# Hybrid encoder layer on eight cores: in-place weight rings, with the low parts split by VectorE and the output slices by GpSimd

## The edit

A slice is now loaded into the place of its low part, the high part goes to a ring of 9, and the low part is written over the loaded slice in a ring of 17. x is loaded into the place of its own low part, all eight blocks of it, so it has no stage. VectorE computes the low parts of all input slices. GpSimd no longer takes part there: it splits (both parts) the first 21 of the 32 output slices, eight of them before the attention and one in each of its first 13 units; ScalarE and VectorE split the last 11. The sum of squares of each token comes from x loaded a second time, by rows, and squared with an accumulated sum on ScalarE, in place of squares of the transposed x added up on VectorE and summed after eight transposes. The constants are loaded by SyncE's queue instead of ScalarE's, and the items of the second pass are normalised in another order and at other steps.

```diff
-RING = 9
+HI_RING, LO_RING = 9, 17
...
-STAGES = 6
...
+RING_PAIRS, HT_PAIRS, KB_PAIRS, VB_PAIRS = (HI_RING + LO_RING) // 2, 4, 2, 2
+LO_ONLY = (LO_RING - HI_RING) // 2
+PAIRS = RING_PAIRS + HT_PAIRS + KB_PAIRS + VB_PAIRS
+IN_HT, IN_KB, IN_VB = RING_PAIRS, RING_PAIRS + HT_PAIRS, RING_PAIRS + HT_PAIRS + KB_PAIRS
+assert S_OUT > LO_RING and (LO_RING - HI_RING) % 2 == 0
+LO_CELLS = LO_RING + PAIRS - RING_PAIRS
...
-EARLY = RING - 3
-PREFETCH = {u: EARLY + i for i, u in enumerate((0, 1, 2, 4, 5, 6))}
...
-LO_DVE = {0} | {s for s in range(S_RAW, NS) if (s - S_OUT) % 2 == 1}
...
+EARLY = 8
+LATE = 30
...
+def in_pair(n):
+    return S_OUT - LO_RING + 2 * n + 1 if n < LO_ONLY else S_OUT - RING_PAIRS + n
...
+def by_pool(s):
+    return S_OUT <= s < S_OUT + PAIRS
...
+ITEM_ORDER = (0, 6, 7, 1, 2, 3, 4, 5, 8, 9)
+SUM_STEP = (0, 1, 2, 4, 5, 6, 8, 10)
+SQUARE_STEP = 3
...
-        ring = alloc(ctx, "w_ring", [P, RING, 2, 512], F32R)
-        stage = alloc(ctx, "w_stage", [P, STAGES, 512])
+        hi_ring = alloc(ctx, "w_high", [P, HI_RING, 512], F32R)
+        with ExitStack() as st:
+            lo_ring_in = alloc(st, "w_loaded", [P, LO_RING, 512])
+        lo_ring = alloc(ctx, "w_low", [P, LO_RING, 512], F32R)
...
-            xst = alloc(st, "x_stage", [P, 2, SEQ])
-            xsq = alloc(st, "x_squares", [P, 2, SEQ])
-            xacc = alloc(st, "x_sum", [P, SEQ])
+            raw = alloc(st, "raw", [P, 8, 512])
+            xn = alloc(st, "x_rows", [P, 2, D_MODEL])
...
+            hT_in = alloc(st, "hT_loaded", [P, KT, 2 * SEQ + HD])
...
+        def low_free(eng, s):
             n = s - S_OUT
-            if s < RING:
-                return
-            if n < RING:
-                wait_used(eng, s - RING)
-            elif n < RING_OUT:
+            if n < 0:
+                if s >= LO_RING:
+                    wait_used(eng, s - LO_RING)
+            elif n < RING_PAIRS:
+                wait_used(eng, in_pair(n))
+            elif n < IN_KB:
                 eng.wait_ge(acc_ready, ACC_OUT)
-            else:
-                wait_used(eng, s - RING_OUT)
-        def stage_free(eng, s):
-            m = s - S_RAW
-            if m < 0:
-                if s >= STAGES:
-                    wait_split(eng, s - STAGES)
-            elif m < RAW_HT:
-                eng.wait_ge(acc_ready, ACC_OUT)
-            elif m < RAW_EARLY:
+            elif n < IN_VB:
                 eng.wait_ge(s_ready, NB)
-            elif m < RAW_EARLY + STAGES:
-                wait_split(eng, S_RAW + m - RAW_EARLY - STAGES)
-            elif m < RAW:
+            elif n < PAIRS:
                 eng.wait_ge(pv_done, NB)
             else:
-                wait_split(eng, s - RAW)
-        def stage_in(eng, s):
-            at, before = stage_slot(s)
-            eng.wait_ge(w_in_s[at], 16 * (before + 1))
+                wait_used(eng, s - PAIRS)
...
+        def slices_of(step):
+            if step < KT - 2:
+                return range(3 * (KT + step + 2), 3 * (KT + step + 3))
+            return range(6 * KT + min(2 * (step - KT + 2), step - KT + 4),
+                         6 * KT + min(2 * (step - KT + 3), step - KT + 5, KT))
...
-                stage_free(sp, s)
-                sp.dma_start(staged(s), weights[w][0, k * P:(k + 1) * P, c0:c0 + n])\
-                    .then_inc(w_in_s[stage_slot(s)[0]], 16)
+                low_free(sp, s)
+                sp.dma_start(loaded(s), weights[w][0, k * P:(k + 1) * P, c0:c0 + n])\
+                    .then_inc(w_in_s[lo_cell(s)], 16)
+            def load_rows(m):
+                if m >= 2:
+                    sp.wait_ge(xn_sq, m - 1)
+                sp.dma_start(xn[:, m % 2, :], x_rows[m * P:(m + 1) * P, :]).then_inc(xn_in[m % 2], 16)
+            constants = [(ident[:, :], ident_c, ident_in), (relb, rel_bias, bias_in),
+                         (onehot_in[:, :], onehot_c, bias_in), (strip_s[:, :], mask_c, bias_in)]
+            constants += [(gains[:, i, :], g[0].partition_broadcast(P), tables_in)
+                          for i, g in enumerate((qn_a, kn_a, qn_b, kn_b))]
+            constants += [(cs[:, i], c.rearrange("(m p) d -> p m d", p=P), tables_in)
+                          for i, c in enumerate((cos_c, sin_c))]
             for k in range(KT):
-                if k >= 2:
-                    sp.wait_ge(x_lo, k)
-                    sp.wait_ge(x_sq, k - 1)
                 if k == 0:
                     for c in range(2):
-                        sp.dma_start(xst[:, 0, 512 * c:512 * c + 512], xT[0:P, 512 * c:512 * c + 512])\
+                        sp.dma_start(x_raw(0, 512 * c, 512 * c + 512), xT[0:P, 512 * c:512 * c + 512])\
                             .then_inc(x_first[c], 16)
                         if c == 0:
                             load_slice(0)
                 else:
-                    sp.dma_start(xst[:, k % 2, :], xT[k * P:(k + 1) * P, :]).then_inc(x_in[k % 2], 16)
+                    sp.dma_start(x_raw(k, 0, SEQ), xT[k * P:(k + 1) * P, :]).then_inc(x_in[k], 16)
                 for s in range(max(3 * k, 1), 3 * k + 3):
                     load_slice(s)
-            for s in range(3 * KT, S_OUT + RING):
+                if 2 <= k < 5:
+                    for dst, src, arrived in constants[4 * (k - 2):4 * (k - 1)]:
+                        sp.dma_start(dst, src).then_inc(arrived, 16)
+                if k == 5:
+                    load_rows(0)
+                if k >= 5:
+                    load_rows(k - 4)
...
-            def lo_slice(s):
-                if s in LO_DVE:
-                    return
-                w = SLICES[s][3]
-                gp.wait_ge(w_hi, hi_count(s))
-                slot = ring_slot(s)
-                gp.tensor_tensor(slot[:, 1, 0:w], staged(s), slot[:, 0, 0:w].bitcast(F32),
-                                 ALU.subtract).then_inc(w_lo_pool, 1)
             def split_slice(s):
-                stage_in(gp, s)
-                slot_free(gp, s)
-                slot = ring_slot(s)
-                link(gp.tensor_copy(slot[:, 0], staged(s)))
-                gp.tensor_tensor(slot[:, 1], staged(s), slot[:, 0].bitcast(F32), ALU.subtract).then_inc(w_lo_pool, 1)
+                slice_in(gp, s)
+                link(gp.tensor_copy(high(s), loaded(s)))
+                gp.tensor_tensor(low(s), loaded(s), high(s).bitcast(F32), ALU.subtract).then_inc(w_lo_pool, 1)
...
-            for s in range(S_OUT + EARLY):
-                if s == 3 * KT:
-                    gp.wait_ge(bias_in, 48)
-                    gp.tensor_copy(onehot[:, :], onehot_in[:, :]).then_inc(onehot_set, 1)
-                lo_slice(s)
+            gp.wait_ge(bias_in, 48)
+            gp.tensor_copy(onehot[:, :], onehot_in[:, :]).then_inc(onehot_set, 1)
+            for s in range(S_OUT, S_OUT + EARLY):
+                split_slice(s)
...
-                if u in PREFETCH:
-                    split_slice(S_OUT + PREFETCH[u])
+                if EARLY + u < PAIRS:
+                    split_slice(S_OUT + EARLY + u)
...
-            for s in range(S_RAW, NS):
-                lo_slice(s)
...
+            def square_rows(m):
+                act.wait_ge(xn_in[m % 2], 16 * (m // 2 + 1))
+                rows = xn[:, m % 2, :]
+                act.activation(rows, rows, ACT.Square, accum_out=msx[:, m:m + 1]).then_inc(xn_sq, 1)
...
-                if k >= 2:
-                    act.wait_ge(x_add, k - 1)
-                act.activation(xsq[:, k % 2, :], xst[:, k % 2, :], ACT.Square).then_inc(x_sq, 1)
-                for dst, src, arrived in constants[2 * (k - 1):2 * k] if k else ():
-                    act.dma_start(dst, src).then_inc(arrived, 16)
-            for s in range(3 * KT, 3 * KT + 3):
+                if k >= SQUARE_STEP:
+                    square_rows(k - SQUARE_STEP)
...
-                dv.wait_ge(w_hi, hi_count(s))
-                slot = ring_slot(s)
-                dv.tensor_tensor(slot[:, 1, 0:w], staged(s), slot[:, 0, 0:w].bitcast(F32),
-                                 ALU.subtract).then_inc(w_lo_dve, 1)
+                dv.wait_ge(w_hi, split_count(s))
+                dv.tensor_tensor(low(s), loaded(s), high(s).bitcast(F32), ALU.subtract).then_inc(w_lo_dve, 1)
...
-                dv.wait_ge(x_sq, k + 1)
-                if k == 0:
-                    dv.tensor_copy(xacc[:, :], xsq[:, 0, :]).then_inc(x_add, 1)
-                else:
-                    dv.wait_ge(x_add, k)
-                    dv.tensor_tensor(xacc[:, :], xacc[:, :], xsq[:, k % 2, :], ALU.add).then_inc(x_add, 1)
+                for s in range(max(3 * k, 1), 3 * k + 3):
+                    lo_slice(s)
+                if k == 5:
+                    tables()
...
+            def row_stats(part, c0, c1):
+                dv.wait_ge(xn_sq, min(c1, MT))
+                if c1 > MT:
+                    link(dv.tensor_copy(msx[0:HD, MT:], msx[P - HD:, MT - 1:MT]))
+                link(dv.tensor_scalar(msx[:, c0:c1], msx[:, c0:c1], 1.0 / D_MODEL, EPS, ALU.mult, ALU.add))
```

(102 more changed lines are left out.)

259 lines of the change are left out of this document (117 added, 142 removed).

## The program it belongs to

```python
h = rms_norm(x, ln_g)
qa, ka, va, ga, qb, kb, vb, gb = split(h @ w_in)              # (1024, 3072)
qa, ka = rms_norm(qa, qn_a) * scale, rms_norm(ka, kn_a)       # 8 heads of 64
ya = mixture_of_dilations(qa, ka, va, rel_bias)               # banded attention
qb = rope(rms_norm(qb, qn_b)) * scale                         # 8 heads
kb = rope(rms_norm(kb, kn_b))                                 # 2 key heads
yb = gqa_dense_blocks(qb, kb, vb)                             # dense attention
x = x + concat(ya * silu(ga), yb * silu(gb)) @ w_out
return x + (p @ w_ple) * sigmoid(x @ w_pgate)
```

## The kernel as it stood

| | |
|---|---|
| time, median of 3 runs | 236.0 us (234.97 to 236.7) |
| the profiled execution | 235.0 us; span of its slowest core 233.2 us |
| spans of the eight cores | 226.1 to 233.2 us |
| granted TensorE clock, die 0 and die 1 | 0.962 and 0.958 |
| busy: TensorE, VectorE, ScalarE, GpSimd | 198.3, 165.2, 142.8, 137.5 us |
| read from HBM, mean rate | 31.58 MB, 138 GB/s |
| shares of the chain of waits | TensorE 38%, GpSimd 18%, DMA 14%, VectorE 12%, ScalarE 8% |

### One profiled run, no edit

The page is one execution under the profiler, slowest core; times in us unless marked ns, Lnnn a source line. Parts: engine busy times, 40 slices in busy tenths (PEclk is TensorE's granted clock), DMA queues, the critical chain, the costliest instruction groups (busy, mean ns, idle before and its releaser), DMA issues.

```text
span 233.2 us, 3164 instructions; the slowest of 8 cores (226.1 to 233.2 us)
## 1 busy us (share of the span) xinstructions
PE 198.3 (85%) x1069; PEld 165.1 (71%) x1069; DVE 165.2 (71%) x224; ACT 142.8 (61%) x265; POOL 137.5 (59%) x121
## 2 busy tenths in 40 slices
PE   6299996289449999999999649999998899989784
PEld 3277775168238988888868438888997899867583
DVE  4458443289975477887788982869888696499982
ACT  2486362476213687664999024848988698596830
POOL 0079949199920579985077944215586441489970
PEclk9679999859967999999999959999999999999999
DMA  3975678885530326666023461003999893019002
GB/s 53 288 254 180 180 206 217 248 241 156 169 93 1 77 72 196 182 184 160 24 80 101 122 188 50 3 0 51 276 266 182 158 317 121 0 27 302 33 5 85
DMA packets 24783, 32.35 MB, mean 139 GB/s; under 512 B 5744, under 2 KB 12528, under 8 KB 24768
## 3 DMA queue, kind: packets, MB, share of 16 engines
q1 hardware_dynamic: 20784, 31.31, 47.2%
q10 hardware_dynamic: 3984, 0.85, 2.1%
HBM read 31.58 MB, written 0.57 MB: 138 GB/s over the span
## 4 chain that ended last, share of the span: by engine, by line
PE 38%; POOL 18%; DMA 14%; DVE 12%; ACT 8%; issue 7%; SPq 1%; POOLq 1%; ACTq 0%; DVEq 0%
POOL w_ring L557 10%; PE ps L1104 9%; PE ps L1105 8%; PE ps L1106 8%; DMA x_stage<-xT_d 8%; DMA w_stage<-w_in_d 7%; PE ps L1281 3%; PE ps L1266 2%; DVE tab_k L867 2%; ACT w_ring L633 2%; PE ps L1208 2%; DVE tab_q L866 2%; POOL w_ring L565 1%; POOL ring_ht L557 1%; POOL OT L572 1%
## 5 line engine op out<-in xcount | busy, mean ns | idle before, releaser
L557 POOL TENSOR_TENSOR w_ring<-w_stage,w_ring 128x512 fp32r<-128x512 f32 (+1 forms) x63 | 94.1, 1523 | 54.7 <-ACT w_ring L633 54.6
L1104 PE MATMUL ps<-w_ring,hT 128*128 128x512 f32 (+1 forms) x171 | 64.7, 378 | 14.4 <-POOL w_ring L557 7.7
L1105 PE MATMUL ps<-w_ring,hT 128*128 128x512 f32 (+1 forms) x171 | 62.4, 365 | 0.0
L1106 PE MATMUL ps<-w_ring,hT 128*128 128x512 f32 (+1 forms) x171 | 62.3, 364 | 0.0
L1104 PEld LDWEIGHTS ps<-w_ring,hT 128*128 128x128 f32 x171 | 33.8, 198 | 22.0 <-issue 10.1
L633 ACT ACTIVATE w_ring<-w_stage 128x512 fp32r<-128x512 f32 (+1 forms) x65 | 35.9, 596 | 9.2 <-DMA w_stage<-w_in_d 8.9
L1106 PEld LDWEIGHTS ps<-w_ring,hT 128*128 128x128 f32 x171 | 33.5, 196 | 5.4
L1105 PEld LDWEIGHTS ps<-w_ring,hT 128*128 128x128 f32 x171 | 33.7, 197 | 4.5
L843 DVE SCALAR_TENSOR_TENSOR hT<-x_stage,small,hT 128x64 fp32r<-128x64 f32 (+2 forms) x17 | 15.9, 975 | 16.4 <-ACT hT L658 11.2
L1021 DVE TENSOR_TENSOR PT<-ps,PT 128x512 fp32r<-128x512 f32 (+1 forms) x32 | 18.4, 618 | 5.1 <-ACT PT L765 5.1
L765 ACT ACTIVATE PT<-ps 128x512 fp32r<-128x512 f32 (+1 forms) x32 | 15.8, 544 | 6.9 <-PE ps L1266 6.2
(11 more groups left out here) (182 smaller groups left out, 422.7 us busy)
## 6 DMA issues: line engine op xcount, KB each, us to landing
w_stage<-w_in_d SPq DMA_DIRECT2D x48, 256.0 KB, 4.5
x_stage<-xT_d SPq DMA_DIRECT2D x7, 512.0 KB, 9.1
w_stage<-w_out_d SPq DMA_DIRECT2D x12, 256.0 KB, 3.2
U<-strip_scratch SPq DMA_DIRECT2D x8, 216.0 KB, 5.7
w_stage<-w_pgate_d SPq DMA_DIRECT2D x6, 256.0 KB, 6.7
w_stage<-w_in_d SPq DMA_DIRECT2D x8, 128.0 KB, 2.3
U<-strip_scratch SPq DMA_DIRECT2D x8, 128.0 KB, 5.7
raw_vb<-w_pgate_d SPq DMA_DIRECT2D x4, 256.0 KB, 8.4
```

What stands on the lines that cost most here:

```text
L557: gp.tensor_tensor(slot[:, 1, 0:w], staged(s), slot[:, 0, 0:w].bitcast(F32), ALU.subtract).then_inc(w_lo_pool, 1)
L1104: pe.matmul(dst, lhs[0], rhs[0], start=first, stop=False, skip_group_check=skip)
L1105: pe.matmul(dst, lhs[1], rhs[0], start=False, stop=False, skip_group_check=skip)
L1106: return pe.matmul(dst, lhs[0], rhs[1], start=False, stop=last, skip_group_check=skip)
```

## A guess before measuring

The prediction took the first pass as bound by delivery of x and weights and the second by TensorE. It summed 236 - 16 + 3 - 4 = 219 us, range 210 to 229 with 8 chances in 10.

## Timing with the edit

New time over old: 1.078, so slower.

The changed kernel takes 254.3 us (253.5 to 263.4, 4 runs) where the kernel before takes 235.5: a ratio of 1.078, 95% interval 1.071 to 1.085. It is 18.8 us slower, not 17 us faster. In some executions, whatever the kernel, the cores of one die are granted a lower clock and the time is longer, so ratios and the times of the experiments are those of executions without that, and for the first three experiments, whose executions all had it on some cores, only stages are compared, on cores with a clock of 0.90 or more.

What follows compares the result with a forecast made beforehand.

Steps and rivals of the forecast that it cites:

- The first pass ends near 62 us, 16 us less: First pass, to about 78 us before: deep rings, without VectorE's sums and GpSimd's share, end it near 62 us.
- The two limits in that sum: First pass: TensorE needs 43 us for its matmuls; 4 MB of x and 6.3 MB of weights take some 45 us.
- the one from deep rings to no waits: First pass: deep rings replace stages of two and six blocks refilled late; part of the 16 us gain.
- The bandwidth that these loads take: First pass, in the slower case: the second load of x takes the bandwidth and leaves a gain of 2 us.
- The second pass, 3 us more: Second pass, bound by TensorE: VectorE gets 24 more low parts, about 0.6 us each, its other work shortens; 3 us more.
- The rotation keeps a busy GpSimd beside it: no change: Dense keys' rotation: GpSimd stays busy beside it, so no change in time.
- The tail, 4 us less: Tail: only 11 slices left to split, on two faster engines, but TensorE needs most of that time; 4 us less.
- The rival of the prediction: VectorE's operations don't shrink: second pass 9 us more, first gains 2, rotation ends 5 later, 248 us; slower had chance 0.06.

Runs made afterwards that it cites:

- the first three experiments: Changed kernel with tables in long pieces; with constants on ScalarE's queue; with constants and rows there. First pass ended at 70.5, 78.7, 79.3 us on full-clock cores.
- the kernel whose TensorE hardly waited: Changed kernel with squares behind the first pass and constants loaded behind the first six slices of the second pass: 247.9 us.
- the kernel with all edits: Changed kernel with late squares, late constants, GpSimd's 13 splits from unit 3 on and the dense values' low parts before slice 52's: 241.0 us, ratio 1.033.

## Afterwards

### Why the prediction was wrong

The prediction was 219 us; the changed kernel took 254.3 where the kernel before took 235.5. The main cause: the change put operations that wait for a late transfer into the middle of engines' in-order programs, ahead of work that was ready. Of the 18.0 us by which the mean span grew, the attention has 12.7, and 9.0 of them went with one edit, GpSimd's splits begun at unit 3 instead of unit 0 (attention 44.5 instead of 53.5 us). And the first pass, which was to give 16 us, gave none: it took 72.6 us instead of 71.0, and 64.2 with the squares moved behind it.

- **"The first pass ends near 62 us, 16 us less."** Wrong: 72.6 us against 71.0 before (means of the cores, by ScalarE's last copy; the prediction took its 16 us from a mark at 78 us, which is 3 to 7 us later). The two limits in that sum, 43 us of TensorE and 45 us of data at 230 GB/s, did not stand in the way. With the squares and the constants out of the pass TensorE was busy for 38.27 of 40 us, data came at 295 GB/s, and its last product started at 52.6 us on the mean of the cores. The step that failed is the one from deep rings to no waits. It treated squares as cost gone or moved, and did not ask what the square at k = 3 waits for: a row block whose load stands in SyncE's queue behind step 5's data. ScalarE waited 23.1 us for it on the slowest core, and through it VectorE and TensorE (18.7 us). With the squares and the loads of their rows behind the pass and nothing else changed, the pass ended at 64.2 us and the kernel took 245.2 us. The bandwidth that these loads take is no rival here: from 55 to 75 us of the changed kernel, with four row blocks on their way, TensorE was busy for 20.00 of 20 us.
- **The constants** stood in no term of the sum. They moved into the same queue as x and the weights, and while they stood there the rate was 23 to 68 GB/s from 24 to 31 us. With the tables in longer pieces little changed (pass end 70.6 us); with all constants issued by ScalarE it was no better (78.7 us on the four cores of full clock, 74.8 on the mean of all). With the squares out of the pass, taking the constants out too let TensorE's last product start at 52.6 instead of 60.2 us. Which of the constants is slow was not tried alone.
- **"The second pass, 3 us more"** was right: 44.8 against 41.5 us. VectorE's low part of 128x512 took 0.69 us where 0.6 was estimated, and VectorE became the limit for a stretch: from 90 to 100 us it was busy for 9.64 us and TensorE for 6.39.
- **"The rotation keeps a busy GpSimd beside it: no change."** Wrong by 4.6 us, for a reason that is not the rotation: its six operations took 6.89 us together where they had taken 10.26, as GpSimd, waiting for slices, was busy beside only part of them. TensorE waited 6.2 us at the start of that pass for the low parts of the dense values, since VectorE stood 5.67 us before slice 52's low part, waiting for ScalarE. With the values put first the pass took 33.2 us. For the rest, 2.4 us, the trace has VectorE's low parts in the path of the rotation; that was not tried alone.
- **"The tail, 4 us less"** was right: 26.9 against 31.2 us. From 212 to 222 us of the kernel before GpSimd and VectorE were busy all of 10 us and TensorE for 8.00; in the tail of the kernel after TensorE was busy for 20.00 us from 226 to 246.
- **The attention** was not in the sum: 12.7 us were put at nothing without a reason. GpSimd's 13 splits of 1.9 us each do fit in 40 us of an engine with little else to do, but that says nothing of when: the slice of unit 0 was issued at 176.9 us, behind ten bias loads, landed at 183.9, and the addition that TensorE needed came at 187.8.
- **The rival of the prediction**, slower because VectorE's operations would not shrink, named the right side and the wrong reason. They did shrink with GpSimd gone, a product of 32 columns from 1,242 to 185 ns, and the rotation's six operations of one size took from 0.68 to 1.78 us. The Trainium skill, "GPSIMD Engine Reference", section "Key points", says that GpSimd shares its SBUF interfaces with VectorE and that instructions with two SBUF inputs contend; this trace agrees, in the rotation of the kernel after, where GpSimd split slices beside some operations only:

```profile
136.34 0.68 DVE L919 TENSOR_TENSOR rawKB<-rawKB,tab_k 128x512 f32<-128x512 f32 x1
137.06 0.69 DVE L920 TENSOR_TENSOR rawKB<-rawKB,tab_k 128x512 f32<-128x512 f32 x1
137.78 0.98 DVE L921 TENSOR_TENSOR rawKB<-rawKB,rope_tmp 128x512 f32<-128x512 f32 x1
138.30 1.62 POOL L600 TENSOR_TENSOR w_low<-w_loaded,w_high 128x512 fp32r<-128x512 f32 x1
138.69 1.78 DVE L922 TENSOR_TENSOR rawKB<-rawKB,rope_tmp 128x512 f32<-128x512 f32 x1
```

With the squares behind the pass, the dense values first and the splits from unit 3 on, the kernel took 239.0 us where the one before took 235.2 (ratio 1.015, 0.999 to 1.030), and the mean span was 230.3 us, 17.1 of the 18.0 us less: these three waits are nearly all of the loss. Whether the change's idea would pay if the constants were out of the way too stays open: with them loaded behind the first pass the same kernel took 241.0 us, because a square then stood in front of ScalarE's copies and waited for a row block behind the constants.

### What to carry to other kernels

When a change moves an operation to another engine or adds one, look for the transfer that it waits for, where that transfer stands in its queue, and what stands behind the operation in its engine's program; an engine's idle time is no room for an operation that waits. Work that is only needed later (squares, splits of later weights) goes behind the work that others wait for, or starts some units after its data was issued. A deep ring removes the waits for places and made the order within one queue the next limit here.

### What the runs showed of the hardware that was not expected

- The line of a DMA issue that takes long names the transfer that is held, not the one that holds. With the tables' pieces eight times longer the hold stayed at some 13 us and moved to three weight loads (8.84 us) and the cosine table (5.08 us).
- A held issue stops the engine whose queue it is: with the constants and rows issued by it, ScalarE took 8.64 us to issue 1 KB and computed nothing for 12.06 us.
- With nothing but x and the weights in the first pass, a core took them at up to 331 GB/s, all eight loading at once (slices of 6.1 us on the page). The page of the kernel before had peaks of 317. The Trainium skill, "DMA: Bandwidth & Descriptors", section "Where 436 GB/s comes from", states about 358 GB/s as HBM's limit for one core. That pass stays below it; over 5 us other stretches read above it, 389 GB/s from 40 to 45 us on core 0 of the kernel after (with a DMA share of 1.07, so the edges of so short a stretch are not exact) and 383 in the attention of the kernel with all edits (core 5), so no trace here bears the limit out for stretches so short.
- The granted clock fell to 0.5, the lower of the two levels, in the slices from 38 to 57 us of the kernel after, behind the long wait of TensorE. It was still 0.50 from 50 to 55 us, when TensorE had begun again at 52.85, and a product had 0.43 us in the chain of waits then, instead of the 0.23 us of full clock from 57 us on. In the kernel whose TensorE hardly waited it stood at 1.00 from 10 to 50 us on core 7.
